# Gate-weighted rows added by diagonal products on TensorE, and the mixer norm's weights multiplied into the split projection weights

**Trace summary.** The page is one execution under the profiler, slowest core; times in us unless marked ns, Lnnn a source line. Parts: engine busy times, 40 slices in busy tenths (PEclk is TensorE's granted clock), DMA queues, the critical chain, the costliest instruction groups (busy, mean ns, idle before and its releaser), DMA issues.

```text
span 1448.1 us, 17700 instructions
## 1 busy us (share of the span) xinstructions
PE 1309.2 (90%) x6300; PEld 1043.6 (72%) x6300; DVE 982.6 (68%) x1396; ACT 802.9 (55%) x1147; POOL 91.4 (6%) x97
## 2 busy tenths in 40 slices
PE   3999998989889999999859999999993999999992
PEld 3787775668677888888648777567763788888871
DVE  3543357654579888888763425676455988888886
ACT  3343334535238888788554334445443688788862
POOL 1000000000011111000220000000001001010001
PEclk9999999999889999999979999989995999999996
DMA  8131013026149999999453101200523699999934
GB/s 289 58 116 58 1 58 117 1 73 261 58 180 355 407 416 413 413 413 375 163 154 117 59 0 59 89 29 1 203 116 144 258 408 412 413 412 408 410 126 186
DMA packets 52849, 297.96 MB, mean 206 GB/s; under 512 B 8848, under 2 KB 11952, under 8 KB 39216
## 3 DMA queue, kind: packets, MB, share of 16 engines
q1 hardware_dynamic: 32192, 243.28, 42.6%
q0 software_dynamic: 9232, 33.98, 6.4%
q10 hardware_dynamic: 11360, 19.86, 3.6%
HBM read 274.03 MB, written 23.07 MB: 205 GB/s over the span
## 4 chain that ended last, share of the span: by engine, by line
PE 77%; DVE 12%; ACT 4%; issue 4%; DMA 1%; POOL 1%; ACTq 0%; POOLq 0%; DVEq 0%
PE bank L1600 67%; PE bank L1696 2%; PE bank L1994 2%; DVE ring_r L1027 2%; PE bank L1683 2%; PE bank L1614 1%; DVE st L1274 1%; DVE X L1557 1%; PE bank L2047 1%; DVE X L1027 1%; DVE split_r L1027 1%; DVE hT L1024 1%; DVE st L1027 1%; POOL ring L559 1%; DVE hT L1285 1%
## 5 line engine op out<-in xcount | busy, mean ns | idle before, releaser
L1600 PE MATMUL bank<-ring_r,split_r 128*128 128x512 f32 (+1 forms) x1984 | 588.9, 386 | 17.1 <-DVE split_r L1027 16.1
L1600 PE MATMUL bank<-split_r 128*128 128x512 f32 x1664 | 539.3, 399 | 13.4 <-DVE split_r L1027 11.0
L1027 DVE TENSOR_TENSOR ring_r<-ring,split_r 128x2048 fp32r<-128x2048 f32 x196 | 443.0, 2288 | 60.1 <-ACT split_r L924 55.1
L924 ACT ACTIVATE split_r<-ring 128x2048 fp32r<-128x2048 f32 x192 | 366.3, 1917 | 108.3 <-PE bank L1600 85.9
L1600 PEld LDWEIGHTS bank<-ring_r,split_r 128*128 128x128 f32 x1984 | 360.3, 191 | 87.3 <-DVE split_r L1027 18.2
L1600 PEld LDWEIGHTS bank<-split_r 128*128 128x128 f32 x1664 | 317.0, 190 | 80.5 <-DVE split_r L1027 12.5
L1027 DVE TENSOR_TENSOR ring_r<-ring,ring_r 128x2048 fp32r<-128x2048 f32 (+1 forms) x28 | 59.9, 2140 | 125.5 <-ACT ring_r L717 125.0
L1027 DVE TENSOR_TENSOR split_r<-bank,split_r 128x512 fp32r<-128x512 f32 x112 | 74.5, 687 | 36.8 <-ACT split_r L850 26.8
L591 POOL DMA_INDIRECT work<-xn_dram,lists x32 | 54.3, 1698 | 462.1 <-PE bank L1994 416.8
L812 ACT ACTIVATE hT<-bank,st 128x512 f32<-128x512 f32 (+3 forms) x64 | 33.8, 528 | 59.8 <-DVE st L1274 58.8
L1600 PE MATMUL bank<-ring 64*128 64x512 f32 (+3 forms) x128 | 53.9, 503 | 4.4 <-ACT hT L812 4.4
(11 more groups left out here) (231 smaller groups left out, 1371.8 us busy)
## 6 DMA issues: line engine op xcount, KB each, us to landing
ring<-in_w_gate SPq DMA_DIRECT2D x32, 2048.0 KB, 10.2
ring<-in_w_up SPq DMA_DIRECT2D x32, 2048.0 KB, 9.9
ring<-in_w_down SPq DMA_DIRECT2D x32, 2048.0 KB, 10.5
ring<-in_w_in SPq DMA_DIRECT2D x10, 2048.0 KB, 8.3
y_dram<-work ACTq DMA_DIRECT2D x30, 512.0 KB, 10.4
ring<-in_w_out SPq DMA_DIRECT2D x4, 2048.0 KB, 7.8
xn_dram<-xn POOLq DMA_DIRECT2D x2, 2048.0 KB, 8.9
X<-in_x SPq DMA_DIRECT2D x4, 512.0 KB, 7.6
```

The lines of the kernel that those rows point to most:

```text
L924: nc.scalar.activation(hi, w, ACT.Copy).then_inc(e_hi.sem, 1)
L1027: return nc.vector.tensor_tensor(o, a, b, op)
L1600: return nc.tensor.matmul(o, w, v, start=first, stop=last)
```

**Old kernel.**

- time, median of 3 (lowest, highest): 1456.13 us (1455.92, 1456.92)
- the profiled execution: its own time, its span: 1450.1 us, 1448.1 us
- TensorE matmul (PE) busy: 1309.2 us, 90%
- VectorE (DVE) busy: 982.6 us, 68%
- ScalarE (ACT) busy: 802.9 us, 55%
- GpSimd (POOL) busy: 91.4 us, 6%
- mean granted TensorE clock: 0.951 of full

**Reference program.**

```python
def rmsnorm(x, g):
    y = x * lax.rsqrt(jnp.mean(x * x, axis=-1, keepdims=True) + EPS)
    return y * g

for l in range(DEPTH):                                # DEPTH = 2; x is 512 x 1024, float32
    h = rmsnorm(x, norm_mix[l])
    proj = h @ w_in[l]                                # 1024 x 2816
    mix = concatenate([diff_attention(...), stick_breaking(...), spatial_gating(...)])
    x = x + mix @ w_out[l]
    x = x + memory_cross_attention(rmsnorm(x, norm_cross[l]), rmsnorm(mem, norm_mem[l]), ...)
    x = x + hierarchical_moe(rmsnorm(x, norm_ffn[l]), ...)   # 16 experts, two chosen per token
return rmsnorm(x, norm_final)

# inside hierarchical_moe
y = sum over e of gates[..., e] * ((silu(h @ w_gate[e]) * (h @ w_up[e])) @ w_down[e])
```

**Change tried.** VectorE makes four diagonal 128x128 matrices out of the second gates (`gate_diag`); TensorE multiplies the second fetched row of each token by them and adds the product to the bank that holds the last expert's rows, so `add_gathered` handles one fetched row per tile where it handled two. The orders of tiles after that are changed on ScalarE and VectorE: two tiles' rows are added before the first tile is finished, and the next tile's squares stand ahead of the splitting of the tile before. The mixer norm's weights go from the turned rows to the weights: the splits of the rows become two wide instructions a tile and engine, and those of the weights become four of a quarter of the length, each with its own factor. The first split of the second projection piece (`q` = 2 and 3) no longer waits for TensorE. The last norm's weights are loaded ahead of the fetches of expert rows, not behind them.

```diff
--- before.py
+++ after.py
@@ -89,6 +89,7 @@
 TURNED = ((0, 5), (4, 5), (1, 5), (5, 5), (2, 5), (6, 6), (3, 7), (7, 4))
 CROSS_BANK = ((0, 1), (2, 4), (5, 3), (6, 7))
 OVER = 3 * E
+X_DONE = (4, 7, 10, 12)
 
 
 B_AT = [0, 512, 1024, 896]
@@ -237,6 +238,7 @@
         yg = [cut(ring[4 + n // 4], 1024 * (n % 4), D) for n in range(2 * T)]
         late_rows = cut(work, 0, T, P)
         late_cols = cut(work, 1024, T, P)
+        gate_diag = cut(work, 1536, T, P)
         x_over, h_over, a_over, t_over = cut(work, 3072, D), cut(work, 2048, D), cut(work, 9728, F), cut(work, 9216, F)
 
         hot = h_flat[:, 0:512].bitcast(BF16).rearrange("p (k t s) -> p k t s", k=2, t=T)
...
-        norm_act = {n: signal(f"norm_{n}_act", C * T if n == "mix" else T) for n in norm_seed}
+        norm_act = {n: signal(f"norm_{n}_act", 2 * T if n == "mix" else T) for n in norm_seed}
...
-        late_made, late_mm = signal("late_made", 1), signal("late_mm", 2 * T)
+        late_made, late_mm = signal("late_made", 2), signal("late_mm", 2 * T)
...
-        x_moe, out_ready, out_stored = signal("x_moe", 4 * T), signal("out_ready"), signal("out_stored", unit=16)
+        x_moe, out_ready, out_stored = signal("x_moe", 3 * T), signal("out_ready"), signal("out_stored", unit=16)
...
@@ -407,9 +409,9 @@
                 eng.wait_ge(*proj(l, 24))
             elif q >= 12:
                 eng.wait_ge(*half_used(l, 6))
-            elif q % 2 == 0 and q >= 2:
+            elif q % 2 == 0 and q >= 4:
                 eng.wait_ge(*half_used(l, q // 2))
-            elif q >= 3:
+            elif q >= 5:
                 eng.wait_ge(*proj(l, 2 * (q - 1)))
 
 
@@ -591,6 +593,8 @@
                     pool.indirect_dma_start(out=xg[:, e % 2, :], out_offset=None, in_=xn_dram[:, :],
                                             in_offset=bass.IndirectOffsetOnAxis(ap=lists[:, e:e + 1], axis=0)
                                             ).then_inc(gathered[e % 2].sem, 16)
+                if l + 1 == DEPTH:
+                    pool.dma_start(rows[:, 0:D], norm_final.partition_broadcast(P)).then_inc(rows_loaded[DEPTH].sem, 16)
                 pool.wait_ge(*pos_ready(l, 1))
                 more = pool.value_load(over[0:1, 0:1], min_val=0, max_val=1)
                 with pool.If(more > 0):
@@ -623,8 +627,6 @@
                 with pool.Else():
                     combine(l, y_dram[0:(E - 1) * P, :])
                 pool.end_ifs()
-            pool.wait_ge(*lists_ready(DEPTH - 1, 1))
-            pool.dma_start(rows[:, 0:D], norm_final.partition_broadcast(P)).then_inc(rows_loaded[DEPTH].sem, 16)
 
 
         @block.scalar
@@ -645,10 +647,10 @@
 
             def norm_high_tile(l, t):
 
-                for c in range(C):
-                    act.wait_ge(*norm_tp["mix"](l, 2 * t + 1 + c // 4))
-                    ins = nc.scalar.activation(hT_r[:, 0, c, t * P:(t + 1) * P], bank[2 * t + c // 4][:, (c % 4) * P:(c % 4 + 1) * P],
-                                               ACT.Copy, scale=gains[:, l, 0, c:c + 1])
+                for half in range(2):
+                    act.wait_ge(*norm_tp["mix"](l, 2 * t + 1 + half))
+                    ins = nc.scalar.activation(hT_r[:, 0, 4 * half:4 * half + 4, t * P:(t + 1) * P],
+                                               bank[2 * t + half][:, :].rearrange("p (c s) -> p c s", c=4), ACT.Copy)
                     ins.then_inc(norm_act["mix"].sem, 1)
                     norm_act["mix"].count += 1
 
@@ -712,9 +714,12 @@
                     else:
                         act.wait_ge(*y_stored[0](l - 1, E // 2))
                         act.wait_ge(*act_tp(l - 1, E))
-                    done(act, nc.scalar.activation(first_half(l, half)[0], ring[slot(p)][:, half * HB:(half + 1) * HB], ACT.Copy), w_hi)
-                    return
-                done(act, nc.scalar.activation(split_half(half, n)[0], piece_half(p, half, n), ACT.Copy), w_hi)
+                    hi = first_half(l, half)[0].rearrange("p (c n) -> p c n", c=4)
+                else:
+                    hi = split_half(half, n)[0]
+                for c in range(4):
+                    ins = nc.scalar.activation(hi[:, c, :], piece_half(p, half, n)[:, c, :], ACT.Copy, scale=gains[:, l, 0, 4 * half + c:4 * half + c + 1])
+                    done(act, ins, w_hi if c == 3 else act_step)
 
             act.wait_ge(*gains_loaded(0, 5))
             for l in range(DEPTH):
@@ -725,20 +730,23 @@
                 else:
                     nc.scalar.preload_act_table_set("natural_log_exp_and_others")
                     act.wait_ge(*xn_stored(l - 1, 1))
-                    for t in range(T):
-                        act.wait_ge(*x_moe(l - 1, 4 * t + 4))
-                        norm_tile("mix", t)
-                        act.wait_ge(*mix_rstd(0, T * (l - 1) + t + 1))
-                        nc.scalar.activation(xn[:, t, :], X[:, t, :], ACT.Copy, scale=stat(SEED + t)).then_inc(norm_xn["mix"].sem, 1)
-                        norm_high_tile(l, t)
+                    for t in range(T + 1):
+                        if t < T:
+                            act.wait_ge(*x_moe(l - 1, X_DONE[t]))
+                            norm_tile("mix", t)
+                        if t:
+                            norm_high_tile(l, t - 1)
+                        if t < T:
+                            act.wait_ge(*mix_rstd(0, T * (l - 1) + t + 1))
+                            nc.scalar.activation(xn[:, t, :], X[:, t, :], ACT.Copy, scale=stat(SEED + t)).then_inc(norm_xn["mix"].sem, 1)
                 for t in range(T) if l == 0 else ():
                     norm_high_tile(l, t)
                 squares = sq_c.rearrange("p (t n) -> p t n", t=T)
                 split_high(l, 2)
+                split_high(l, 3)
                 for t in range(T):
                     act.wait_ge(*proj_dve(l, t + 1))
                     done(act, nc.scalar.activation(cuv[:, t, 0:256], bank[W_BANK[t]][:, 256:512], ACT.Gelu_apprx_tanh), proj_act)
-                split_high(l, 3)
                 split_high(l, 4)
                 for t in range(T):
                     act.wait_ge(*proj(l, 4 + t + 1))
@@ -1007,7 +1015,7 @@
             act.wait_ge(*xn_stored(DEPTH - 1, 1))
             nc.scalar.preload_act_table_set("natural_log_exp_and_others")
             for t in range(T):
-                act.wait_ge(*x_moe(DEPTH - 1, 4 * t + 4))
+                act.wait_ge(*x_moe(DEPTH - 1, X_DONE[t]))
                 norm_tile("mix", t)
             for t in range(T):
                 act.wait_ge(*out_ready(0, t + 1))
@@ -1051,16 +1059,11 @@
             def norm_low_tile(l, t):
 
                 s = slice(t * P, (t + 1) * P)
-                for c in range(C):
-                    if c % 4 == 0:
-                        dve.wait_ge(*norm_act["mix"](l, C * t + c + 4))
-                    ins = nc.vector.scalar_tensor_tensor(hT_r[:, 1, c, s], bank[2 * t + c // 4][:, (c % 4) * P:(c % 4 + 1) * P],
-                                                         gains[:, l, 0, c:c + 1], hT_r[:, 0, c, s].bitcast(F32),
-                                                         ALU.mult, ALU.subtract)
-                    if c < C - 1:
-                        ins.then_inc(dve_step.sem, 1)
-                        dve_step.count += 1
-                done(dve, ins, norm_dve["mix"])
+                for half in range(2):
+                    dve.wait_ge(*norm_act["mix"](l, 2 * t + half + 1))
+                    cs4 = slice(4 * half, 4 * half + 4)
+                    done(dve, tt(hT_r[:, 1, cs4, s], bank[2 * t + half][:, :].rearrange("p (c s) -> p c s", c=4),
+                                 hT_r[:, 0, cs4, s].bitcast(F32), ALU.subtract), norm_dve["mix"] if half else dve_step)
 
             def split_low(l, q):
                 p, half, n = split_piece(l, q)
@@ -1072,10 +1075,11 @@
                     done(dve, tt(ring_r[slot(p)][:, r], ring[slot(p)][:, r], out_half(q // 2 - 6, half).bitcast(F32), ALU.subtract), w_low)
                     return
                 if q < 2:
-                    hi, lo = first_half(l, half)
-                    done(dve, tt(lo, ring[slot(p)][:, half * HB:(half + 1) * HB], hi.bitcast(F32), ALU.subtract), w_low)
-                    return
-                done(dve, tt(lo, piece_half(p, half, n), hi.bitcast(F32), ALU.subtract), w_low)
+                    hi, lo = [v.rearrange("p (c n) -> p c n", c=4) for v in first_half(l, half)]
+                for c in range(4):
+                    ins = nc.vector.scalar_tensor_tensor(lo[:, c, :], piece_half(p, half, n)[:, c, :], gains[:, l, 0, 4 * half + c:4 * half + c + 1],
+                                                         hi[:, c, :].bitcast(F32), ALU.mult, ALU.subtract)
+                    done(dve, ins, w_low if c == 3 else dve_step)
 
             def norm_evac_tile(l, name, g, t, b):
 
@@ -1173,10 +1177,10 @@
                 done(dve, nc.vector.tensor_reduce(stat(LAM, 2), cut(rot[:, 0, :], 0, 2, 64), AX.X, ALU.add), lam_sum)
```

(42 more changed lines are left out.)

**Estimate beforehand.** TensorE's work fills most of the span; the change acts in three short places where TensorE waits. Gains of 4.2 + 4.7 + 1.4 + 1.0 less 1.0 us give 10.3 us off: 1446 us, range 1441.5 to 1451.

**Outcome.** The kernel needs nearly the same time, 0.47% less.

| | before | after |
|---|---|---|
| time, median (lowest to highest), 9 runs each | 1453.45 us (1449.58 to 1456.92) | 1445.77 us (1442.26 to 1448.35) |
| ratio, after to before | | 0.9953, 95% interval 0.9933 to 0.9973 |
| the profiled execution: own time, span | 1450.1 us, 1448.1 us | 1445.77 us, 1444.1 us |
| busy PE, DVE, ACT | 1309.2, 982.6, 802.9 us | 1328.2, 985.5, 817.3 us |
| mean granted TensorE clock | 0.951 | 0.954 |

The kernel is faster by 0.47%, which is 6.8 us of 1453.45. Over nine runs the kernel before has a lower median than over the three shown ahead (1453.45 against 1456.13 us), so the gain is to be read from the ratio: 0.27 to 0.67%, where 1446 of 1456.13 us would be 0.70%.

What follows compares the result with a forecast made beforehand.

Steps and rivals of the forecast that it cites:

- The change of layer: Between the layers: some 6.2 us a tile instead of 9.46, first tile 2.3 us later, third tile's scaled rows 4.2 us earlier.
- The end: End of the last layer: four gated adds and a load wait go, new waits cost some 2.7 us, leaving 4.7 us gained.
- the new waits: End of the last layer: waits for fetched rows and diagonal products, costing some 2.7 us.
- the wait of 2.21 us for the last norm's weights: End of the last layer: this wait of 2.21 us was to go.
- The first projection: First layer: shorter splits bring the first product about 1.4 us earlier; early split of the second piece about 0.5 us per layer.
- The weight splits: Wide projection pieces: each split 1 us longer, most of it hidden behind TensorE, 1 us cost in all.
- The rival, the longer split on TensorE's path at every wide piece: Twenty wide pieces each 1 us longer: 20 us against 11.3 us gained, 1465 us; slower by over 0.2% given 0.05.

**Why the prediction was right on the gain's places and took the cost for too small.**

The main cause of the gain is that the second gated add of each tile went from VectorE, where the tiles queue at the end, to TensorE, which stood idle there. With the second fetched row put back on VectorE alone, and all else of the change kept, the kernel took 0.9983 of the time before (0.9963 to 1.0003), where the changed kernel took 0.9953 (0.9933 to 0.9973) and, measured again, 0.9945 (0.9927 to 0.9962). By these medians 4.4 to 5.5 us of the gain go with it, and 3.5 us of them are seen at the end, which went from 35.5 to 39.1 us.

At the change of layer the same run lost 3.2 us, from 61 to 64.2 us, but that cannot all be put down to the add: the kernel that keeps the diagonal products and only moves the gating input's norm ahead of a weight split took 63.8 us there. In both profiles the next layer's first weights were split about 1 us later, after a longer wait for their load, and TensorE took 8.80 us instead of 7.11 us to spread the last expert's rows. So these profiles leave the diagonal products between 0.4 and 3.2 us at this place, and 3.8 of its 7.0 us came without them. That these and the 2.1 us of the first projection hardly show in the kernel's time is the cost of the longer weight splits, 5 to 10 us.

The prediction summed 10.3 us off, 0.7%; 0.47% came (0.27 to 0.67%), 6.8 us. Its gains came about as large as it said or larger, 14.0 us by the stages of the first profile; the cost of the longer weight splits, set at 1 us, is where the step failed. That the total came out as near as it did is in part luck, as a gain that was larger by 2.8 us at the change of layer stood against a cost that was larger by 4 to 9 us.

- **The change of layer: right in its size, in part for another reason.** The prediction had a tile every 6.2 us instead of 9.46 us, the first tile 2.3 us late, and the third tile's scaled rows 4.2 us early. Measured from the start of the last down product the pace was 5.89 us, the first tile 2.1 us late (20.80 against 18.68 us) and the third 5.0 us early (32.58 against 37.59 us). The whole stage went from 67.96 to 60.92 us, 61.10 us in a second profile. The prediction took one gated add out of each tile's time, but with that add back on VectorE a tile still followed the other after 6.43 us and then 5.89 us; with the norm's weights back in the rows' splits it was 7.18 us. So the pace came from the shorter splits and the new order of tiles more than from the add. The 2.1 us have another part than the prediction said: ScalarE copied the last expert's rows behind the longer split, so the products that spread them began 7.34 us after the down product instead of 6.13 us.
- **The end: right sum, one part put down to the wrong cause.** 4.7 us were predicted and 4.85 us came (40.31 to 35.46 us). Four gated adds went, and the new waits, 2.14 + 0.42 + 0.17 = 2.7 us, were as large as said. But the wait of 2.21 us for the last norm's weights went because the changed kernel comes to them later, not because they are loaded earlier: with the load put back behind the fetches the end took 35.58 us, as the first last-norm instruction then stood 19 us after the down product's start, and the load had landed 18.3 us after it before the change.
- **The first projection: right, and given back ahead of it.** 1.4 + 0.5 us were predicted for the first layer; it went from 34.65 to 32.52 us. But the turning of the rows that opens it began 2.0 us later (43.73 against 41.75 us). In both kernels it began 0.1 us after VectorE had ended its second copy of the memory values, at 43.63 us now and at 41.64 us before, and the copies now stand behind the longer splits. A group of products ahead of it took 10.20 us in this profile and 8.64 us before, but that did not set the start: with the last norm's weights loaded late the group took 8.53 us, and the turning still began at 43.80 us.
- **The weight splits: the term that was mis-sized.** The prediction said that a wide split gets longer by 1 us and that most of it hides behind TensorE, and left 1 us in all. A piece got longer by 1.9 us: four quarters on ScalarE took 2.99 us against 1.92, on VectorE 3.12 us against 2.29. And it did not hide in the rest of the projections: the norm of the gating input comes behind a split on ScalarE and VectorE, and TensorE waited for it ahead of the gating's products, 1.84 us in the first layer where it had waited 1.23 us, and 1.04 us in the second, where it had not waited. Those stages went from 39.07 to 41.75 us and from 34.40 to 39.33 us, in the second profile to 40.17 and 36.13 us. With whole splits and the weights left out they took 39.05 and 34.42 us. So there the cost is 2.8 us by the second profile and 7.6 us by the first. With 2 us at the start and 0.6 us in the first scores the term is some 5 to 10 us, not 1 us.
- **What lies between 2.8 and 7.6 us is granted clock.** In the second layer, after the same pause of 1.02 to 1.04 us, the clock fell in one profile, to a mean of 0.68 and 0.61 over the next two stretches (part at 1.2 GHz, part at 2.4 GHz), and stayed at 1.00 in the other; the gating's products and the next half piece took 5.39 and 12.79 us in the one, 3.75 and 11.17 us in the other. In the first layer it fell in both, further in the first profile, where the gating's products took 6.47 us against 4.76 us. The Trainium skill (TensorE: Matmul & The Clock Gate, "What's actually happening") says that the watch on TensorE's activity runs freely and does not start with the kernel, so that where the clock changes differs from run to run; these two profiles of one program agree.
- **The rival, the longer split on TensorE's path at every wide piece, 1465 us, did not come.** Only the places next to the group norm, the copy of the last rows and the first memory values showed it; in the stage with the scores it was 0.6 us.
- **Folding the weights carried no gain.** With the weights multiplied into the turned rows again and whole weight splits the kernel took 0.9958 of the time before (0.9941 to 0.9975), not told apart from the changed kernel: 2.9 us lost in the first projection and some 3.5 us at the change of layer stand against what the projections and the splits get back.

What stays open is how the 0.17% that remain without the diagonal products (the interval touches none) share out between the order of tiles, the shorter splits of the rows and the early split of the second piece; no run took the order alone back. Open too is why the stage up to the last expert of the first layer took 477.4 us in the profiles of two kernels and 478.4 to 481.0 us in the six others. Its instructions are the same, and in its first 60 us the granted clock was 0.94 in the two and 0.86 to 0.91 in the six; what set it there is not shown.

**What to carry to other kernels.**

Where tiles queue on one engine while another stands idle, one of the queue's steps can be worth moving to the idle engine, even if that engine takes longer for it (here two products of 0.88 us against an add of 1.30 us): a product with a diagonal matrix adds scaled rows in the bank that is read anyway. It paid at the end of this kernel, where the adds were on the path, and less where other steps set the pace. A factor that is cheap per element is not cheap when it cuts one instruction into four; look at what stands behind the longer instruction in the program of its own engine, not only at whether the consumer of its result is busy. When a wait goes after several edits, put each back alone before crediting one of them, and look at the same stage in a run whose edit does not touch it: here the change of layer moved by some 2.7 us without being touched.

**What the runs showed of the hardware.**

An instruction on 512 columns that takes its factor from a column of SBUF took 723 ns on ScalarE and 752 ns on VectorE; four of them in a row took 2.99 and 3.12 us, against 1.92 and 2.29 us for one copy or subtraction of 2048 columns without a factor. A VectorE subtraction on 512 columns without a factor, its first operand in PSUM, took 687 ns, so the factor cost some 65 ns there, as an estimate. The Trainium skill (ScalarE: Activation LUTs, "What ACT_TABLE_LOAD costs") gives 0.833 ns a column and about 93 ns for each operand that is read per partition. By that slope, as an estimate, the traces leave 1915 - 1706 = 209 ns fixed without the factor and 723 - 427 = 296 ns with it, a difference of 87 ns, close to the page's 93 ns.

A pause of about 1 us ahead of the gating's products was followed by a lower granted clock in two of the four profiles that had it unaltered in the second layer (the changed kernel and the one with the late load, 39.3 us for the stage) and by none in two (the changed kernel again and the one with the second row on VectorE, 36.1 us for the stage). Where the pause was 0.30 us or none, in the four other profiles, the clock stayed at 1.00. In the first layer the pause was 1.22 to 1.88 us, and the clock fell behind it in all eight profiles.
